# Final normalisation of a decoder step: part of the scaling moved from VectorE to GpSimd, and its squares, sums and roots regrouped

### What does this kernel compute?

```python
def rmsnorm(x, g):
    y = x * lax.rsqrt(jnp.mean(x * x, axis=-1, keepdims=True) + EPS)
    return y * g

# end of the layer, and of the program
gate = jax.nn.sigmoid(rmsnorm(h, g_ple) @ w_pg + b_pg)
h = h + gate * (p @ w_pp)
y = rmsnorm(h, g_final)
```

### What was edited?

- GpSimd, not VectorE, multiplies y_mid (block 1) by rstd, in one instruction instead of two halves, and stores it in one DMA instead of two. It also multiplies chunks 4 to 7 of block 2 (y_last[2] and y_last[3]).
- VectorE makes chunks 0 to 3 of block 2 from h, gain and rstd in one step each; ScalarE's products with the gain for these chunks (at i == 16) are gone. The four stores of block 2 are issued in the order 0, 2, 1, 3.
- The squares of blocks 0 and 1 for the final norm are one instruction each (behind tiles 15 and 19) instead of two halves.
- The row sums and the root of norm 3 (the one ahead of PLE) and its reciprocal for block 1 come one tile earlier. The reciprocal of block 1 in the final norm comes ahead of the first two additions of block 2's squares, no longer behind them.

```diff
--- before.py
+++ after.py
@@ -552,8 +552,11 @@
         for n in range(N_PLE + RAW, N_ALL):
             sp.wait_ge(w_split, n - RAW + 1)
             weights(n)
-        for i in range(4):
-            sp.wait_ge(n32_ready, NRB + 1 + i + 1)
+        for i in (0, 2, 1, 3):
+            if i < 2:
+                sp.wait_ge(n32_ready, NRB + 1 + i + 1)
+            else:
+                sp.wait_ge(y_scaled, i)
             sp.dma_start(yT[:, 2 * i:2 * i + 2, rows(NRB - 1)], y_last[i]).then_inc(y_tail, 16)
 
 
@@ -602,10 +605,17 @@
 
         pool.wait_ge(n32_ready, NRB + 1)
         pool.dma_start(yT[:, :, rows(0)], n32[:, :, :]).then_inc(y_out, 16)
-        for x in range(2):
-            pool.wait_ge(y_scaled, x + 1)
-            pool.dma_start(yT[:, KH * x:KH * (x + 1), rows(1)], y_mid[:, KH * x:KH * (x + 1), :]).then_inc(y_out, 16)
-        pool.wait_ge(y_out, 16 * NRB)
+        pool.wait_ge(y_gained, KC)
+        pool.wait_ge(one_free, 4 + Y_PLE + 2)
+        nc.gpsimd.tensor_tensor(y_mid, y_mid, rstd[:, 1:2, :].broadcast_to([P, KC, RB]), ALU.mult).then_inc(y_scaled, 1)
+        pool.wait_ge(y_scaled, 1)
+        pool.dma_start(yT[:, :, rows(1)], y_mid).then_inc(y_out, 16)
+        pool.wait_ge(one_free, 4 + Y_PLE + 3)
+        for i in (2, 3):
+            pool.wait_ge(y_gained, KC + 2 * (i - 1))
+            nc.gpsimd.tensor_tensor(y_last[i], y_last[i], rstd[:, NRB - 1:NRB, :].broadcast_to([P, 2, RB]), ALU.mult)\
+                .then_inc(y_scaled, 1)
+        pool.wait_ge(y_out, 16 * (NRB - 1))
         pool.wait_ge(y_tail, 16 * len(y_last))
         pool.wait_ge(out_state, 16 * (2 + CC))
         pool.wait_ge(kpe_out, 16)
@@ -1114,8 +1124,8 @@
             pe.wait_ge(w_split, N_PLE + PLE_ORDER.index(f"pp{o // 4}") + 1)
             contract(ps[:, b + 1, 0:RB], PLE_RING[f"pp{o // 4}"], r, VC, (hid_hi, hid_lo),
                      (o % 4) * VC * P).then_inc(pair_ready, 1)
-            if i in (2, 5):
-                norm_sum(3, 1 + i // 5, Y_PLE - 2 + i // 5)
+            if i in (1, 4):
+                norm_sum(3, 1 + i // 4, Y_PLE - 2 + i // 4)
             if i in (17, 21):
                 norm_sum(4, (i - 17) // 4, Y_PLE + (i - 17) // 4)
         norm_sum(4, 2, Y_PLE + 2)
@@ -1674,16 +1684,6 @@
             nc.scalar.activation(dst, h[:, c, rows(r)], ACT.Copy, scale=gain[:, G_FIN + c:G_FIN + c + 1])\
                 .then_inc(y_gained, 1)
 
-        def half_squares(r, x):
-
-            sq_half_c = slice(KH * x, KH * (x + 1))
-            if x == 0:
-                act.wait_ge(sq_summed, 4 * NRB + r)
-            act.wait_ge(ple_added, 4 * r + 4 + 4 * NRB * x)
-            ins = nc.scalar.activation(sq[:, sq_half_c, :], h[:, sq_half_c, rows(r)], ACT.Square)
-            if x:
-                ins.then_inc(sq_ready, 1)
-
         def last_square(c):
 
             act.wait_ge(ple_added, 2 * 4 * NRB - KC + c + 1)
@@ -1698,7 +1698,7 @@
                 embed_high(2)
                 high(N_PLE + PLE_ORDER.index("g3"), PLE_RING["g3"])
                 squares(3, 2, one_free, 4 + Y_PLE - 2)
-            if i == 2:
+            if i == 1:
                 norm_root(1, Y_PLE - 2)
             if i == 3:
                 gain_high(G_PLE, 2)
@@ -1709,12 +1709,8 @@
             if 8 <= i < 12:
                 x = f"g{i - 4}"
                 high(N_PLE + PLE_ORDER.index(x), PLE_RING[x])
-            if i in (14, 15, 18, 19):
-                half_squares((i - 14) // 4, i % 4 - 2)
-            if i == 16:
-                act.wait_ge(ple_added, 4 * NRB)
-                for c in range(4):
-                    gained(y_last[c // 2][:, c % 2, :], c, NRB - 1)
+            if i in (15, 19):
+                squares(4, (i - 15) // 4, ple_added, i + 1)
             if i == 20:
                 for c in range(4):
                     gained(y_mid[:, c, :], c, 1)
@@ -2517,14 +2513,6 @@
             ve.wait_ge(sq_half, 2 * (5 * NRB - 1) + c - 2)
             nc.vector.tensor_tensor(out, sq[:, 0, :], sq[:, c, :], ALU.add).then_inc(done, 1)
 
-        def middle(x):
-
-            c = slice(KH * x, KH * (x + 1))
-            ve.wait_ge(one_free, 4 + Y_PLE + 2)
-            ve.wait_ge(y_gained, 4 + KH * (x + 1))
-            nc.vector.tensor_tensor(y_mid[:, c, :], y_mid[:, c, :], rstd[:, 1:2, :].broadcast_to([P, KH, RB]), ALU.mult)\
-                .then_inc(y_scaled, 1)
-
         for i, (o, r) in enumerate(PLE_TILES):
             t = T_PLE + i
             ve.wait_ge(pair_ready, t + 1)
@@ -2541,8 +2529,9 @@
                 low(N_PLE + PLE_ORDER.index("g3"), PLE_RING["g3"])
             if i == 1:
                 gain_low(3, 1, G_PLE)
+            if i == 2:
+                norm_recip(3, 1)
             if i == 3:
-                norm_recip(3, 1)
                 norm_sum(3, 2, Y_PLE - 2)
                 ve.wait_ge(one_free, 4 + Y_PLE - 1)
             if i == 4:
@@ -2558,8 +2547,8 @@
                 low(N_PLE + PLE_ORDER.index(x), PLE_RING[x])
             if i in (15, 20):
                 norm_sum(4, i // 20, None if i == 15 else Y_PLE)
-            if i == 17:
-                norm_recip(4, 0)
+            if i in (17, 21):
+                norm_recip(4, (i - 17) // 4)
             if i == 18:
                 norm_scale(4, 0, Y_PLE, G_FIN)
             if i == 21:
@@ -2568,21 +2557,19 @@
                 nc.vector.tensor_tensor(sq[:, 0:2, :], sq[:, 0:2, :], sq[:, 2:4, :], ALU.add).then_inc(sq_half, 1)
                 ve.wait_ge(sq_half, half + 1)
                 nc.vector.tensor_tensor(sq[:, 0, :], sq[:, 0, :], sq[:, 1, :], ALU.add).then_inc(sq_half, 1)
-                norm_recip(4, 1)
             if i >= 22:
                 last_add(i - 18, sq[:, 0, :], sq_half)
-            if i == 22:
-                middle(0)
         last_add(KC - 2, sq[:, 0, :], sq_half)
         ve.wait_ge(one_ready, Y_PLE + 2)
         last_add(KC - 1, red[:, :], sq_summed)
-        middle(1)
         norm_recip(4, 2)
         ve.wait_ge(one_free, 4 + Y_PLE + 3)
-        for x in range(4):
-            ve.wait_ge(y_gained, (2, 4, KC + 6, KC + 8)[x])
-            nc.vector.tensor_tensor(y_last[x], y_last[x], rstd[:, NRB - 1:NRB, :].broadcast_to([P, 2, RB]), ALU.mult)\
-                .then_inc(n32_ready, 1)
+        for c in range(4):
+            last = nc.vector.scalar_tensor_tensor(out=y_last[c // 2][:, c % 2, :], in0=h[:, c, rows(NRB - 1)],
+                                                  scalar=gain[:, G_FIN + c:G_FIN + c + 1], in1=rstd[:, NRB - 1, :],
+                                                  op0=ALU.mult, op1=ALU.mult)
+            if c % 2:
+                last.then_inc(n32_ready, 1)
 
     ctx.close()
```

### What does the profiler show before the change?

How to read it: one execution, slowest core, us unless ns; L and a number is a source line. 1 busy time by engine, 2 the same in 40 slices (tenths; PEclk the granted TensorE clock), 3 DMA queues, 4 the chain that set the end, 5 groups by cost and what they waited for, 6 DMA issues and landing times.

```text
span 2223.0 us, 38289 instructions
## 1 busy us (share of the span) xinstructions
PE 2131.1 (96%) x13700; PEld 2022.4 (91%) x13700; DVE 1550.2 (70%) x2477; ACT 805.9 (36%) x1436; POOL 97.0 (4%) x158
## 2 busy tenths in 40 slices
PE   7899999999999899988989899899999999999897
PEld 7899999999999899866656799899999999999796
DVE  7766667766766766677887746766766776676767
ACT  7332223233222324135565534233222223322534
POOL 0000000000000000022332100000000000000000
PEclk9999999999999999999999999999999999999998
DMA  4111111111111232046554401111111112211202
GB/s 140 38 57 44 40 47 52 42 57 57 43 42 57 83 109 86 27 134 107 149 167 124 154 22 37 39 57 57 38 43 51 52 42 57 57 38 57 76 29 79
DMA packets 81846, 149.32 MB, mean 67 GB/s; under 512 B 14305, under 2 KB 36258, under 8 KB 81506
## 3 DMA queue, kind: packets, MB, share of 16 engines
q1 hardware_dynamic: 72338, 121.14, 18.3%
q0 software_dynamic: 8192, 25.54, 4.1%
q10 hardware_dynamic: 1232, 1.54, 0.2%
HBM read 137.76 MB, written 10.42 MB: 67 GB/s over the span
## 4 chain that ended last, share of the span: by engine, by line
PE 83%; DVE 9%; ACT 5%; issue 2%; DMA 1%; POOLq 0%; ACTq 0%; DVEq 0%; POOL 0%; SPq 0%
PE ps L618 25%; PE ps L619 25%; PE ps L620 25%; PE ps L790 2%; DVE cacc L2245 1%; PE ps L872 1%; DVE stat L2304 1%; PE ps L886 1%; PE ps L897 1%; DMA h<-in_xT 1%; PE ps L805 1%; DVE xf_T L1811 1%; ACT pr L1470 1%; PE ps L928 1%; DVE rstd L1761 1%
## 5 line engine op out<-in xcount | busy, mean ns | idle before, releaser
L618 PE MATMUL ps<-n_hi,blo 128*128 128x352 f32 x1312 | 427.5, 326 | 14.6 <-DVE n_lo L2054 7.7
L620 PE MATMUL ps<-n_hi,bhi 128*128 128x352 f32 x1312 | 423.8, 323 | 0.0
L619 PE MATMUL ps<-n_lo,bhi 128*128 128x352 f32 x1312 | 423.8, 323 | 0.0
L618 PE MATMUL ps<-H,blo 128*128 128x352 f32 x1056 | 344.0, 326 | 14.1 <-DVE h L1908 9.3
L1908 DVE SCALAR_TENSOR_TENSOR h<-ps,h 128x352 f32<-128x352 f32 x528 | 267.1, 521 | 111.5 <-PE ps L620 106.9
L619 PE MATMUL ps<-L,bhi 128*128 128x352 f32 x1056 | 340.4, 322 | 0.0
L620 PE MATMUL ps<-H,bhi 128*128 128x352 f32 x1056 | 340.3, 322 | 0.0
L1181 ACT ACTIVATE bhi<-raw 128x512 fp32r<-128x512 f32 x264 | 164.5, 626 | 314.6 <-PE ps L620 312.2
L618 PEld LDWEIGHTS ps<-n_hi,blo 128*128 128x128 f32 x1312 | 248.7, 190 | 17.2 <-issue 15.9
L618 PE MATMUL ps<-n_hi,wlo 128*128 128x352 f32 x720 | 238.8, 332 | 13.2 <-issue 6.0
L619 PEld LDWEIGHTS ps<-n_lo,bhi 128*128 128x128 f32 x1312 | 249.1, 190 | 0.2
(11 more groups left out here) (225 smaller groups left out, 3296.3 us busy)
## 6 DMA issues: line engine op xcount, KB each, us to landing
raw<-in_ffw SPq DMA_DIRECT2D x264, 256.0 KB, 2.7
raw<-in_wstream SPq DMA_DIRECT2D x35, 512.0 KB, 3.6
tT<-in_cacheT SPq DMA_DIRECT2D x64, 144.0 KB, 3.3
tT<-in_cacheT POOLq DMA_DIRECT2D x64, 144.0 KB, 3.4
tN<-in_cache SPq DMA_DIRECT2D x64, 128.0 KB, 3.0
tN<-in_cache POOLq DMA_DIRECT2D x64, 128.0 KB, 3.1
hsave<-h POOLq DMA_DIRECT2D x3, 1408.0 KB, 6.1
h<-hsave SPq DMA_DIRECT2D x3, 1408.0 KB, 10.3
```

What stands on the lines that cost most here:

```text
L618: nc.tensor.matmul(out, w_l, x_h, start=first, stop=False, skip_group_check=onto)
L619: nc.tensor.matmul(out, w_h, x_l, start=False, stop=False, skip_group_check=onto)
L620: return nc.tensor.matmul(out, w_h, x_h, start=False, stop=last, skip_group_check=onto)
```

### How long did it take before?

| | before |
|---|---|
| time, median of 3 | 2224.71 us (2220.26 to 2226.95) |
| profiled execution, its own time | 2224.71 us |
| span of its trace | 2223.0 us |
| PE busy | 2131.1 us (96%) |
| DVE busy | 1550.2 us (70%) |
| ACT busy | 805.9 us (36%) |
| POOL busy | 97.0 us (4%) |

### What did the forecast say?

TensorE sets the pace up to tile 21 of the last stage, then a serial VectorE and ScalarE chain. -1.5 + 1.2 + 4.6 + 1.5 = +5.8 us gives 2230.5 us; some 2223 us without waiting, about 2233 us at worst.

### Did it help?

Slower: a run takes 0.53% more time than it did.

The changed kernel takes 2236.01 us (median of 6 runs, 2233.78 to 2241.28), the kernel before beside it 2225.99 us: ratio 1.0053, 95% interval 1.0041 to 1.0065. It is slower by about 0.5%. In all, 15 runs of the changed kernel took 2233.72 to 2241.28 us, with a median of 2237.98 us, so the loss in device time is some 10 to 12 us.

What follows compares the result with a forecast made beforehand.

Steps and rivals of the forecast that it cites:

- its way to a real slowdown: End of last stage: GpSimd starts before the last half addition, so tiles 22 and 23 follow it; 2.5 us more, about 2233 us.
- Moving the sums of norm 3 costs nothing: Last stage: the earlier sum and root of norm 3 shift work under a busy TensorE; given no cost.
- The squares in one piece: Behind tile 19: middle block's squares as one instruction, 2.55 us against 1.37 us; about 1.2 us more reaches the chain.
- 1.54 us of y_mid work taken off the path: Serial chain at the end: the first half of the y_mid scaling leaves VectorE, removing 1.54 us.
- VectorE waits for GpSimd's whole instruction: Additions of tile 22: VectorE's two-SBUF-operand instruction waits during GpSimd's y_mid product, estimated at 5.1 us; about 4.6 us on the chain.
- The ending: Last block's scaling: four VectorE and two GpSimd products take turns, 4.8 us against 3.3 us before; +1.5 us.

### Why was the prediction wrong?

The forecast was 2230.5 us, +5.8 us and just inside no change; its way to a real slowdown gave about 2233 us. Measured: 2236.01 us, ratio 1.0053 (1.0041 to 1.0065), a real slowdown, above both figures. The medians differ by 10.0 us (12.0 us with all 15 runs of the changed kernel), and the two profiled runs by 12.1 us from tile 0 of the last stage on. The terms below are read from these two. VectorE's reciprocals of block 1 and of block 2 in the final norm cut the end of the program: the first is called the middle reciprocal, the second the last. The two half additions are the first additions of block 2's squares, of 704 and 352 columns.

**The main cause.** GpSimd's product of y_mid holds up VectorE on the path that sets the end. The second half addition took 6.40 us instead of 0.53 us, 5.9 us lost for 1.54 us of y_mid work taken off that path: 4.3 us net. With the y_mid product alone back on VectorE, the stretch from the middle to the last reciprocal fell from 18.25 to 13.92 us. Together with the ending, 1.9 us, where the two engines share the last scaling, it makes half of the 12.1 us. The next largest piece, 3.7 us, is the step that the prediction got wrong.

**Moving the sums of norm 3 costs nothing: wrong, and the largest miss.** The prediction gave the earlier sums and root no cost, as work shifted "under a busy TensorE". TensorE is busy there only because each row sum finds its input ready. The sum of block 2 stood behind tile 5. One tile earlier, in the changed kernel, TensorE came to it at 2111.75 us while VectorE finished the additions at 2114.54 us. The 2.84 us idle was followed by a granted clock of 0.50. The kernel before with only this part of the change took 2229.41 us against 2224.83 us, ratio 1.0017 (1.0008 to 1.0027), and 3.8 us more up to tile 20. The trace of the kernel before had it:

```profile
2115.93 0.53 DVE L1756 TENSOR_TENSOR red<-sq 128x352 f32<-128x352 f32 x1
2116.62 0.75 PE L636 MATMUL ps<-red,ones 128*128 128x352 f32 x2
```

The additions ended at 2116.46 us, and the row sum started at 2116.62 us. The slack was 0.16 us. The row sum moved forward by one tile, 4.8 us, the additions by only 1.6 us (from 21.96 to 20.34 us behind the start of tile 0).

**The squares in one piece, 1.2 us: right.** The stretch from tile 20 to the middle reciprocal grew by 1.1 us.

**1.54 us of y_mid work taken off the path: right.** The first half of the product is gone from it, and comes back to it when the product goes back to VectorE.

**VectorE waits for GpSimd's whole instruction, 4.6 us: the mechanism right, the size 1.3 us short.** The wait was 5.9 us. Two terms made the forecast short. GpSimd took 6.2 to 6.6 us for 2816 columns, not the 5.1 us scaled from a square of 1408 columns; the square reads one operand twice where the product reads two, but no run here shows that this is the reason. And GpSimd's start caught the second half addition, so nothing of tile 22 ran in the meantime. The prediction named this as its way to a real slowdown, priced at 2.5 us more, and it came so. With the reciprocal behind the half additions, the product from PSUM and the sigmoid ran during GpSimd's product, the addition to h waited instead (4.82 us), the stretch between the reciprocals was 2.6 us shorter, and the kernel took 2232.29 us, ratio 1.0032.

The Trainium skill's page "SBUF — State Buffer", section "SBUF: two separate sides", says that VectorE and GpSimd have a pair of ports in common, held exclusively for a whole instruction, on VectorE's side by instructions with two SBUF inputs, among others. The traces agree: 6.40 us with two SBUF inputs, 0.52 us with one in PSUM, and with eight GpSimd instructions in place of one no wait above about 0.8 us. The Trainium skill's "GPSIMD Engine Reference", section "Elementwise — side-by-side cycle accounting", gives about 2.6 cycles a column for two inputs; at its 1.2 GHz an estimate from that page is 6.1 us for 2816 columns. The traces have 6.21 and 6.64 us.

**The reciprocal ahead of the half additions: left out of the sum.** With all of y_mid on VectorE, the additions' 1.36 us stand behind the middle reciprocal, and the stretch from it to the last one, 13.92 us, is still 1.04 us longer than before.

**The ending, 1.5 us: nearly right.** It lost 1.9 us. VectorE's four products took 4.89 us beside the two of GpSimd and 2.07 us without them. With all of the last scaling on VectorE, and the stores in their old order, the stretch from the last reciprocal to the end fell from 11.76 to 9.94 us; 1.2 of these 1.8 us are the earlier end of the last product, the rest comes behind it, with the stores.

Measured terms: 3.7 (sums of norm 3) + 1.1 (squares) + 1.0 (order) + 4.3 (GpSimd's product of y_mid, net) + 1.9 (ending) = 12.0 us. The prediction had 0 + 1.2 + 0 + 3.1 + 1.5 = 5.8 us for them.

### What carries over to other kernels?

Before work goes to GpSimd, list VectorE's instructions with two SBUF inputs that will run beside it: each on the critical path can wait for the whole of GpSimd's instruction, so what counts is GpSimd's longest instruction, not its idle time. A sum that a busy TensorE does in between has a moment at which its input is ready; move it earlier only by the slack that the trace shows, since the idle costs the wait and, in all six traces with the moved sums here, a slower clock behind it. If GpSimd must have the work, small instructions bound each wait, and a start where VectorE reads PSUM hides a part of it. Here these took 3.0 and 2.6 us off the stretch between the two reciprocals and left most of the loss: the kernels took 2235.17 and 2232.29 us, the one before beside them 2224.83 us.

### What did the runs show of the hardware?

- When both engines wait for the same reciprocal, it is not fixed how their turns fall. In the changed kernel VectorE had its first product of the last scaling in 0.57 us and the second ended 2.5 us behind the first one's start. In two other kernels (y_mid in eight instructions, and the reciprocal behind the additions) the first two products took 4.0 us, and the stretch from the last reciprocal to the end was 12.87 and 12.82 us instead of 11.76 us. Why it falls one way or the other wasn't tried.
- GpSimd took 1.80 ns a column for the square of one operand (2.53 us for 1408 columns) and 2.2 ns for a product of two (6.21 us for 2816 columns; the 6.64 us of the changed kernel began 0.6 us before VectorE's first half addition ended). GpSimd's spans are rough.
- The granted clock behind a wait isn't always the same. Behind the idle of 2.8 to 2.9 us in the six kernels with the moved sums it was 0.50. Behind an idle of 3.41 us near the start of the stage it was 1.00 in the kernel before and 0.50 in the kernel with those sums at their old tiles and all scaling on VectorE, whose instructions are the same up to there; its first product of tile 8 came 0.9 us later than before, counted from tile 0, and that of tile 20 1.0 us later. PE of the kernel before behind that idle:

```profile
2096.30:2098.30 2.00, 2.00 (x12) 1.00 0.00 0
2098.30:2100.30 2.00, 2.00 (x15) 1.00 0.78 264
```

and of the other one:

```profile
2096.70:2098.70 2.00, 1.97 (x7) 0.50 0.00 0
2098.70:2100.70 2.00, 2.00 (x9) 0.50 0.76 219
```

So two executions of like code differed by about a microsecond here. The main terms don't hang on it: in the six kernels with the moved sums the stretch from tile 0 to tile 20 is 99.91 to 100.10 us, and at the end of the program kernels with the same code agree within 0.15 us (18.25 and 18.25 us, 13.92 and 13.92 us, 12.88 and 12.87 us between the two reciprocals).
